# Preparing the MLP's first operands inside the out projection of a one-core decoder layer

### What is the reference?

```python
# prompt: 2048 tokens, sample: 8 x 4 tokens, d_model 1024, d_ff 4096, float32
mix = jnp.concatenate([o_a, o_b], axis=-1) @ w_o
x = x + gate_m * rmsnorm(mix, g_post_mix)
h = rmsnorm(x, g_pre_ffn) * (1 + scale_f) + shift_f
y = jnp.square(jax.nn.relu(h @ w_up)) @ w_down
x = x + gate_f * rmsnorm(y, g_post_ffn)
```

### What was edited?

The first group's weights and slices 0 and 1 of the first half's turned rows are loaded, summed and split inside the out projection. The weights are loaded at its start; slice 0 is loaded behind tile 9 and slice 1 behind tile 13. Pieces of the work stand behind tiles 8 to 13 and 15 (`between`) and around the sample tile, all sums of this half on VectorE. Slices 2 and 3 stay in the MLP. For this, buffers of both stages lie at fixed addresses; the sums of the rows are formed in the buffer of the low parts; the squares of the out projection go into x_mid_normed; and the MLP's gate is spread by TensorE in the down projection instead of at the MLP's start. The y rows and the down weights' odd parts use the buffers of the rows' parts. The semaphores of the new `Front` object are cleared at the kernel's end.

```diff
+class Front:
+    def __init__(self, nc, ctx):
+        sem = lambda x: m.sem("mlp_" + x)
+        self.wsum = at("w_sums", [P, 4, 512], F32, offset=13440)
+        self.wr = [at(f"w_raw_{q}", [P, 2 * D], F32, offset=(21632, 221120)[q]) for q in range(2)]
+        self.whi = at("w_hi", [P, 7, 512], FR, offset=192448)
+        self.wlo = at("w_lo", [P, 7, 512], FR, offset=206784)
+        self.h = [at(f"h_split_{s}", [P, 2, 7, 512], FR, offset=32640 + 28672 * s) for s in (0, 2, 1, 3)]
+        self.hf = [at(f"h_sums_in_place_{s}", [P, 2, 7, 512], F32, offset=32640 + 28672 * s) for s in (0, 2, 1, 3)]
+        self.ur = [at(f"u_rows_{q}", [P, 2 * D], F32, offset=167808 + 8192 * q) for q in range(3)]
+        self.s_wr = [sem(f"w_loaded_{q}") for q in range(2)]
+        self.s_hr = [sem(f"h2_loaded_{s}") for s in range(4)]
+        self.s_ws, self.s_wh, self.s_wl = sem("w_sum_step"), sem("w_hi_split"), sem("w_lo_split")
+        self.s_tp, self.s_tv, self.s_hh, self.s_hl = sem("h_sums_13"), sem("h_sums_24"), sem("h_hi_split"), sem("h_lo_split")
...
+    def first_raw(self, s):
+        return (self.wr[1], self.ur[2], self.ur[0], self.ur[1])[s]
...
+def front_load_w(sp, io, f):
+    sp.dma_start(f.weights(0), io["w_up"][:, 0:2 * P].rearrange("(k p) f -> p k f", p=P)).then_inc(f.s_wr[0], 16)
+
+
+def front_load_h(sp, io, f, s):
+    sp.dma_start(f.first_raw(s)[:].rearrange("p (a t) -> p a t", a=2),
+                 io["h2T"].rearrange("p (a k) t -> p a k t", a=2)[:, :, s, 0:T // 2]).then_inc(f.s_hr[s], 16)
+
+
+def front_w_hi(nc, act, f, step):
+    a, raw = nc.scalar, f.weights(0)
+    by_k = lambda x: x.rearrange("p (k f) -> p k f", k=4)
+    if step == 0:
+        act.wait_ge(f.s_wr[0], 16)
+        ins = a.copy(by_k(f.whi[:, 0]), raw[:, 0:4, 0:P])
+    elif step == 1:
+        act.wait_ge(f.s_ws, 4)
+        ins = a.copy(f.whi[:, 1:3], f.wsum[:, 0:2])
+    elif step == 2:
+        ins = a.copy(by_k(f.whi[:, 3]), raw[:, 4:8, 0:P])
...
+def front_w_sums(nc, dve, k, f):
+    v, raw = nc.vector, f.weights(0)
+    by_k = lambda x: x.rearrange("p (k f) -> p k f", k=4)
+    a11, a12, a21, a22 = raw[:, 0:4, 0:P], raw[:, 4:8, 0:P], raw[:, 0:4, P:2 * P], raw[:, 4:8, P:2 * P]
+    dve.wait_ge(k["states_stored"], 64)
+    dve.wait_ge(f.s_wr[0], 16)
+    v.tensor_tensor(by_k(f.wsum[:, 1]), a21, a22, ALU.add).then_inc(f.s_ws, 1)
+    v.tensor_tensor(by_k(f.wsum[:, 2]), a11, a21, ALU.subtract).then_inc(f.s_ws, 1)
+    dve.wait_ge(f.s_ws, 1)
+    v.tensor_tensor(by_k(f.wsum[:, 0]), by_k(f.wsum[:, 1]), a11, ALU.subtract).then_inc(f.s_ws, 1)
+    dve.wait_ge(f.s_ws, 3)
+    v.tensor_tensor(by_k(f.wsum[:, 3]), a12, by_k(f.wsum[:, 0]), ALU.subtract).then_inc(f.s_ws, 1)
...
+def front_w_lo(nc, dve, f, step):
...
+def front_h_sums(nc, dve, f, s):
+    v, h2, lo = nc.vector, f.blocks(f.first_raw(s)), f.hf[s][:, 1]
+    dve.wait_ge(f.s_hr[s], 16)
+    v.tensor_tensor(lo[:, 2], h2[:, 0, 1], h2[:, 0, 0], ALU.subtract).then_inc(f.s_tp, 1)
+    v.tensor_tensor(lo[:, 4], h2[:, 1, 1], h2[:, 0, 1], ALU.subtract).then_inc(f.s_tp, 1)
+    dve.wait_ge(f.s_tp, 2 * s + 1)
+    v.tensor_tensor(lo[:, 1], h2[:, 1, 1], lo[:, 2], ALU.subtract).then_inc(f.s_tv, 1)
+    dve.wait_ge(f.s_tv, 2 * s + 1)
+    v.tensor_tensor(lo[:, 6], h2[:, 1, 0], lo[:, 1], ALU.subtract).then_inc(f.s_tv, 1)
+
...
+def front_h_hi(nc, act, f, s, part):
+    a, h2, hi, lo = nc.scalar, f.blocks(f.first_raw(s)), f.h[s][:, 0], f.hf[s][:, 1]
+    if part == 0:
+        act.wait_ge(f.s_hr[s], 16)
+        ins = a.copy(hi[:, 0], h2[:, 0, 0])
+    elif part == 1:
+        ins = a.copy(hi[:, 3:6:2], h2[:, 1])
+    elif part == 2:
+        act.wait_ge(f.s_tv, 2 * s + 1)
+        ins = a.copy(hi[:, 1], lo[:, 1])
+    else:
+        act.wait_ge(f.s_tv, 2 * s + 2)
+        ins = a.copy(hi[:, 2:7:2], lo[:, 2:7:2])
+    ins.then_inc(f.s_hh, 1)
+
...
+def front_h_lo(nc, dve, f, s, part):
+    h2, hi, lo, sums = f.blocks(f.first_raw(s)), f.h[s][:, 0], f.h[s][:, 1], f.hf[s][:, 1]
+    minus = lambda out, x, y: nc.vector.tensor_tensor(out, x, y.bitcast(F32), ALU.subtract)
+    dve.wait_ge(f.s_hh, 4 * s + part + 1)
+    if part == 0:
+        ins = minus(lo[:, 0], h2[:, 0, 0], hi[:, 0])
+    elif part == 1:
+        ins = minus(lo[:, 3:6:2], h2[:, 1], hi[:, 3:6:2])
+    elif part == 2:
+        ins = minus(lo[:, 1], sums[:, 1], hi[:, 1])
+    else:
+        dve.wait_ge(f.s_tv, 2 * s + 2)
+        dve.wait_ge(f.s_tp, 2 * s + 2)
+        ins = minus(lo[:, 2:7:2], sums[:, 2:7:2], hi[:, 2:7:2])
+    ins.then_inc(f.s_hl, 1)
...
+def out_projection(nc, io, k, f):
...
+        def skeleton(eng, pre, post, between=lambda t: None):
 
             pre(0, 0, 0)
-            with eng.Fori(0, NT // 2 - 1) as i:
...
                 post(i * 2 + 1, 1, i)
-            last = NT // 2 - 1
-            pre(NT - 1, 1, last)
-            post(NT - 2, 0, last)
-            pre(NT, 0, last + 1)
-            post(NT - 1, 1, last)
-            post(NT, 0, last + 1)
+            for t in range(NT // 2, NT):
+                pre(t + 1, (t + 1) % 2, (t + 1) // 2)
+                post(t, t % 2, t // 2)
+                between(t)
...
+                front_load_w(sp, io, f)
...
                     if t + 2 <= NT:
                         load_x(t + 2, t % 2)
                     store(t, t % 2)
+                    if t == 9:
+                        for p in range(2):
+                            sp.wait_ge(s_h2s[p], 16 * 5)
+                        front_load_h(sp, io, f, 0)
+                    if t == 13:
+                        sp.wait_ge(s_oh, NT + 2)
+                        sp.wait_ge(s_ol, NT + 2)
+                        front_load_h(sp, io, f, 1)
                 for p in range(2):
...
-                    a.activation(sq[0:n].rearrange("p (b c) -> p b c", b=2), po[0:n, p], ACT.Square, accum_out=sm[0:n, p, 0, 0:1]
+                    act.wait_ge(s_tr, t + 1)
+                    a.activation(xn[0:n, p].rearrange("p (b c) -> p b c", b=2), po[0:n, p], ACT.Square, accum_out=sm[0:n, p, 0, 0:1]
                                  ).then_inc(s_sa, 1)
                     ahead(t, p, u)
+                    if is_sample(t):
+                        front_h_hi(nc, act, f, 1, 0)
+                        front_h_hi(nc, act, f, 1, 1)
                     act.wait_ge(s_x1, t + 3)
                     act.wait_ge(s_sa, t + 3)
-                    a.activation(sq[0:n], x1[0:n, p], ACT.Square, accum_out=sm[0:n, p, 1, 0:1]).then_inc(s_sb, 1)
+                    a.activation(xn[0:n, p], x1[0:n, p], ACT.Square, accum_out=sm[0:n, p, 1, 0:1]).then_inc(s_sb, 1)
+                    if is_sample(t):
+                        front_h_hi(nc, act, f, 1, 2)
                     act.wait_ge(s_rb, t + 1)
-                    act.wait_ge(s_tr, t + 1)
                     a.mul(xn[0:n, p], x1[0:n, p], sm[0:n, p, 1, 2:3]).then_inc(s_xn, 1)
                 pre(0, 0, 0)
                 act.wait_ge(s_w, 2 * KD * 16)
...
+                def between(t):
+                    if t == 8:
+                        front_w_hi(nc, act, f, 0)
+                    elif t == 9:
+                        front_w_hi(nc, act, f, 1)
+                        front_w_hi(nc, act, f, 2)
+                    elif t == 10:
+                        front_w_hi(nc, act, f, 3)
+                        front_w_hi(nc, act, f, 4)
+                    elif t == 12:
+                        front_h_hi(nc, act, f, 0, 0)
+                        front_h_hi(nc, act, f, 0, 1)
+                    elif t == 13:
+                        front_h_hi(nc, act, f, 0, 2)
+                        front_h_hi(nc, act, f, 0, 3)
+
+                skeleton(act, lambda *_: None, post, between)
+                front_h_hi(nc, act, f, 1, 3)
 
             @block.gpsimd
...
+                def between(t):
+                    if t == 8:
+                        front_w_sums(nc, dve, k, f)
+                    elif t == 9:
+                        front_w_lo(nc, dve, f, 0)
+                        front_w_lo(nc, dve, f, 1)
+                    elif t == 10:
+                        for step in range(2, 5):
+                            front_w_lo(nc, dve, f, step)
+                    elif t == 11:
+                        front_h_sums(nc, dve, f, 0)
+                    elif t == 12:
+                        front_h_lo(nc, dve, f, 0, 0)
+                        front_h_lo(nc, dve, f, 0, 1)
+                    elif t == 13:
+                        front_h_lo(nc, dve, f, 0, 2)
+                        front_h_lo(nc, dve, f, 0, 3)
+                    elif t == 15:
+                        dve.wait_ge(s_mm, NT + 3)
+                        front_h_sums(nc, dve, f, 1)
 
...
                     dve.wait_ge(s_x[p], u * 16 + 16)
                     v.tensor_tensor(x1[0:n, p], x1[0:n, p], xt[0:n, p], ALU.add).then_inc(s_x1, 1)
+                    if is_sample(t):
+                        front_h_lo(nc, dve, f, 1, 0)
+                        front_h_lo(nc, dve, f, 1, 1)
```

(176 more changed lines are left out.)

117 lines of the change are left out of this document (54 added, 63 removed).

### What does the profiler show before the change?

The page is one execution under the profiler, slowest core; times in us unless marked ns, Lnnn a source line. Parts: engine busy times, 40 slices in busy tenths (PEclk is TensorE's granted clock), DMA queues, the critical chain, the costliest instruction groups (busy, mean ns, idle before and its releaser), DMA issues. The chain is left out here.

```text
span 2816.4 us, 38746 instructions
## 1 busy us (share of the span) xinstructions
PE 2592.6 (92%) x15328; PEld 2135.3 (76%) x15328; DVE 1667.1 (59%) x2399; ACT 986.6 (35%) x1702; POOL 222.5 (8%) x338
## 2 busy tenths in 40 slices
PE   6999999997668789799689999999999999999998
PEld 4898989996446666588567777788877777788886
DVE  4646555554667767455475446655556565667767
ACT  3434343332134455333344444543421111122221
POOL 1000010000001111111110001000000000001102
PEclk7999999997779999899899999999999999999999
DMA  7554545454367455455422333322332222223332
GB/s 252 162 161 135 184 122 167 124 154 144 105 182 182 119 163 135 137 174 177 154 92 90 97 113 135 120 102 108 120 135 88 83 82 83 114 105 135 136 152 105
DMA packets 334566, 375.02 MB, mean 133 GB/s; under 512 B 41676, under 2 KB 275187, under 8 KB 326188
## 3 DMA queue, kind: packets, MB, share of 16 engines
q1 hardware_dynamic: 313260, 328.86, 37.0%
q10 hardware_dynamic: 15520, 24.52, 2.4%
q0 software_dynamic: 5616, 19.29, 2.1%
HBM read 267.31 MB, written 106.25 MB: 133 GB/s over the span
## 5 line engine op out<-in xcount | busy, mean ns | idle before, releaser
L3307 DVE TENSOR_TENSOR y<-y,mlp_ps 128x1024 f32<-128x1024 f32 x240 | 292.7, 1220 | 216.7 <-PE mlp_ps L83 216.0
L81 PE MATMUL proj_ps<-h_hi,w_in_hi 128*128 128x262 f32 x1408 | 406.0, 288 | 9.9 <-DVE h_lo L688 8.2
L82 PE MATMUL proj_ps<-h_lo,w_in_hi 128*128 128x262 f32 x1408 | 401.1, 285 | 0.0
L83 PE MATMUL proj_ps<-h_hi,w_in_lo 128*128 128x262 f32 x1408 | 400.7, 285 | 0.0
L81 PEld LDWEIGHTS proj_ps<-h_hi,w_in_hi 128*128 128x128 f32 x1408 | 266.8, 189 | 19.7 <-issue 12.5
L82 PEld LDWEIGHTS proj_ps<-h_lo,w_in_hi 128*128 128x128 f32 x1408 | 268.2, 190 | 0.0
L83 PEld LDWEIGHTS proj_ps<-h_hi,w_in_lo 128*128 128x128 f32 x1408 | 267.1, 190 | 0.0
L2706 PE MATMUL mlp_ps<-h_rest_hi,w_hi 128*128 128x512 f32 x640 | 254.3, 397 | 2.4 <-ACT product_sums L2910 2.0
L2707 PE MATMUL mlp_ps<-h_rest_lo,w_hi 128*128 128x512 f32 x640 | 250.3, 391 | 0.0
L2708 PE MATMUL mlp_ps<-h_rest_hi,w_lo 128*128 128x512 f32 x640 | 250.2, 391 | 0.0
L81 PE MATMUL mlp_ps<-w_down_odd_hi,h_first_hi 128*128 128x512 f32 x512 | 200.5, 392 | 0.2 <-DVE h_first_lo L3089 0.2
(11 more groups left out here) (568 smaller groups left out, 5139.8 us busy)
## 6 DMA issues: line engine op xcount, KB each, us to landing
w_in_raw<-in_w_in SPq DMA_DIRECT2D x88, 512.0 KB, 4.0
u_scratch<-u_rows SPq DMA_DIRECT2D x32, 1024.0 KB, 5.1
w_raw<-in_w_down SPq DMA_DIRECT2D x32, 1024.0 KB, 5.0
u_rows<-u_scratch SPq DMA_DIRECT2D x32, 1024.0 KB, 7.0
w_raw<-in_w_up SPq DMA_DIRECT2D x31, 1024.0 KB, 5.6
proj_scratch<-chunk_out ACTq DMA_DIRECT2D x88, 256.0 KB, 2.0
w_ada_cols<-in_w_ada SPq DMA_DIRECT2D x8, 2048.0 KB, 7.9
qkv<-proj_scratch SPq DMA_DIRECT2D x16, 768.0 KB, 6.4
```

What stands on the lines that cost most here:

```text
L81: nc.tensor.matmul(out, whi, mhi, start=first, stop=False)
L82: nc.tensor.matmul(out, whi, mlo, start=False, stop=False)
L83: return nc.tensor.matmul(out, wlo, mhi, start=False, stop=last)
L3307: v.tensor_tensor(acc, acc, ps[:, b:b + 2], ALU.add).then_inc(s_y, 1)
```

### What were the times without the change?

| | before |
|---|---|
| time, median of three runs | 2825.36 us (2822.2 to 2826.9) |
| the profiled execution's own time | 2818.12 us |
| its span | 2816.4 us |
| TensorE busy | 2592.6 us (92%) |
| VectorE busy | 1667.1 us (59%) |
| ScalarE busy | 986.6 us (35%) |
| GpSimd busy | 222.5 us (8%) |
| granted TensorE clock, mean | 0.958 of full speed |
| out projection, first product to last turning | 1171.0 to 1385.6 us |
| MLP, first product to end | 1408.0 to 2816.4 us |

### Did it help?

The kernel needs nearly the same time, 0.3% more.

| | before | after |
|---|---|---|
| time, median of seven runs | 2824.32 us (2820.78 to 2827.28) | 2832.73 us (2828.39 to 2835.69) |
| ratio, 95% interval | | 1.003 (1.002 to 1.0039) |
| the profiled execution's own time | 2818.12 us | 2830.33 us |
| its span | 2816.4 us | 2828.6 us |
| TensorE busy | 2592.6 us | 2613.5 us |

The forecast was 2820 us, some 5 us faster; 2832.73 us is 8.4 us slower. TensorE is busy 21 us longer with the same 15,328 matmuls, at nearly the same mean clock.

The account below looks back on a forecast made before the run. It took TensorE, with VectorE's chain only 0.6 us ahead, to bound the out projection, and VectorE's sums and splits the MLP's start. Terms 25 - 9.5 - 3.3 - 3 - 2 - 1, put at about 5 us gained, gave 2820 us, range 2809 to 2832.

Parts of the forecast that it names:

- The way to the slower side that it named: Out projection: six stalls lower the granted clock, 2 us lost per tile, 12 us more, time 2832 us; slower overall: 0.18.
- The second pair starts 25 us sooner after the MLP's start.: MLP's start: with weights and slices 0 and 1 prepared ahead, the second pair begins some 26 us after the stage starts.
- The six pieces of VectorE work in the out projection stall TensorE by 9.5 us.: Behind tiles 8 to 13: 13.1 us of VectorE work, 0.6 us to spare per tile, TensorE stalls about 9.5 us.
- The sums and splits around the sample tile lengthen the path to the barrier by 3.3 us.: Before the barrier: slice 1's sums ahead of the sample tile, and two of its splits, add 3.3 us.
- The first load of weights ahead of the first mixed_T costs 3 us.: Out projection's start: the weights' load goes ahead of the first mixed_T, for which the stage waits, about 3 us.
- The gate matmuls cost 2 us in the down projection.: The MLP's gate matmuls, 3.75 us at the low clock, move from a wait into the full down projection: 2 us.
- The further clearing of semaphores costs 1 us.: Kernel's end: one further clearing of semaphores adds 1 us.

### Why was the prediction wrong?

**The main cause of the slowdown.** The change placed the MLP's buffers by address, and so moved the split rows against the split weights. The start of the moving operand (the rows) less that of the stationary one (the weights) is now 192 bytes modulo 256, that is 64 bytes short of a multiple of 256; before, all matmul operands began at the same place of every 256 bytes. The spacing of the up projection's 2688 fp32r matmuls of 512 columns rose from 226.7 to 233.3 ns at the full clock, with no wait in between; the stage took 639.9 us instead of 626.0 from the second pair on. Every second step of the down projection lost about 2 ns a matmul, some 4 us in all. Together some 18 us. With the two weight buffers 64 bytes lower and nothing else changed in the MLP, the kernel took 2810.7 us against 2823.6 for the kernel before, ratio 0.9954 (0.9937 to 0.9972). The old kernel with 64 unused bytes between the same buffers took 2836.0 us, ratio 1.0047 (1.003 to 1.0064); with 256 unused bytes it took 2825.8 beside 2825.0 (one run each).

**The step that failed.** The prediction summed stalls, waits and moved work: "The sum is 25 - 9.5 - 3.3 - 3 - 2 - 1, about 5 us gained". As written these terms come to 6.2, not 5, which changes nothing in the outcome. It took for granted that 5760 matmuls (2688 up, 3072 down) of unchanged shape, type and order keep their duration. The change said in so many words that buffers are placed by address, and this had no term; it cost the 18 us above, more than the whole forecast gain. The way to the slower side that it named was another one: the granted clock falling in the out projection's stalls. It did not fall: the granted clock was 1.00 from 1300 to 1390 us, all six stalls included. That this other way gave 2832 us, next to the measured 2832.7, is a coincidence.

The terms that it had, one by one:

- *The second pair starts 25 us sooner after the MLP's start.* Right: 25.9 us. The load took 5.4 us, each of the two slices 6.55 and the second pair's preparation 6.9, where 5.5, 6.7 and 7 were forecast.
- *The six pieces of VectorE work in the out projection stall TensorE by 9.5 us.* Right in place and kind, somewhat too large: six intervals from turning to turning took 78.6 us where six took 70.7 before, 7.9 us more. The profile shows 6.7 us of it as waits. Five of the pieces cost 0.7 to 0.8 us less than they last, near the 0.6 to spare of the forecast, and the last cost 1.6 us less.
- *The sums and splits around the sample tile lengthen the path to the barrier by 3.3 us.* Right: the sample tile's turning waited 12.37 instead of 9.00 us.
- *The first load of weights ahead of the first mixed_T costs 3 us.* Right: 2.9 us more to the first product.
- *The gate matmuls cost 2 us in the down projection.* Right: 1.95 us.
- *The further clearing of semaphores costs 1 us.* Not seen: the time from the last product to the end was 14.0 us before, 13.3 after, and 14.5 with the weights 64 bytes lower.

With every term at what it measured, and none for the semaphores, they come to some 10 us gained (25.9 - 7.9 - 3.4 - 2.9 - 1.95). With the weights 64 bytes lower, so that the old spacing is back, the kernel gained 12.9 (2823.6 less 2810.7; from its interval 8 to 18), and its profiled execution took 10.4 us less than that of the kernel before from the mixer's last matmul on. So the idea of the change works, and the addresses took back more than it gave.

**What the runs leave open.** Why a distance costs time was not tried. In the up projection the spacing grows with the distance from the start of the stationary to that of the moving operand: at 0, 64, 128 and 192 bytes modulo 256 TensorE does 884, 875, 863 and 859 matmuls in the same 200 us. That the loading of the next weights and the streaming of the rows get in each other's way would fit, as the profile has weight loads busy for 165.6 of the 200 us in which the old kernel's matmuls leave no gap, but it is only argued. The Trainium skill, page "TensorE: Matmul & The Clock Gate", section "Back-to-back issue gap", says that in a stream of weight loads and matmuls the spacing is set by both; the runs agree in so far as the place of one operand against the other changes it, from 884 to 859 matmuls in 200 us. Distances that are no multiples of 64 were not run, nor other widths and types. That the first stages took 6.3 us longer in the profiled execution of the kernel after is no effect of the change: the old kernel with 256 unused bytes, whose first stages are those of the kernel before, reached the mixer's end at 1159.7 us, and the kernel before at 1151.1. Three kernels ran once only (rows 64 bytes lower, 128 and 256 unused bytes), so what is read from them rests on their traces.

### What carries over to other kernels?

When a change moves buffers that TensorE reads, compare matmuls at the full clock before and after: count those of one undisturbed stretch, or take the spacing of their starts, before looking at waits. Keep the stationary and the moving operand of hot fp32r matmuls at equal places modulo 256 bytes; a packing allocator that holds only blocks of whole 2 KB does this by chance, and one small buffer between them, or a hand-made address map, undoes it. A prediction of a re-placement needs a term for this, or at least a rival with a price: here 6.6 ns on 227.

### What did the runs show of the hardware?

- The spacing of fp32r matmuls of 128x512 depends on where the moving operand begins against the stationary one: 226.7 ns at a distance of 0 modulo 256 bytes, 229 to 230 at 64, some 232 at 128, 233.3 at 192. The duration shown for one matmul stays at 0.39 us in both timelines; only the starts move apart.
- The absolute place made no difference where both operands had the same: 227 ns with both at 128 bytes past a multiple of 256 (the kernel after with its weights 64 bytes lower) and with both at 64 (the odd steps of the down projection with the rows 64 bytes lower).
- Stalls of 0.5 to 1.6 us, one for each tile of 12.5 to 13.6 us, left the granted clock at 1.00, the 2.4 GHz level, from 1300 to 1390 us.
